# The first stick head's scores and softplus issued beside the last piece of the input projection

## The diff under test

The three parts of the first stick head's scores, and the transpose of the modulation columns, are issued before the last of the 14 projection pieces and no longer behind it. ScalarE runs that head's three exp and log pairs ahead of the copies of the last group. VectorE takes the maximum of each part as soon as it can, but waits for all 28 units before it writes the split, since the split's region is an operand of the last piece. For the first softmax head the wait for all units is replaced: the first block of scores waits for bank 0's copy, the second for bank 1's, and the wait for all comes behind them.

```diff
--- before.py
+++ after.py
@@ -688,25 +688,29 @@
                     ins = act.activation(gateT[:, r, :], src, ACT.Exp, scale=-1.0)
                 ins.then_inc(S["unit_ready"], 1)
 
+            def exp_clamped(h, n):
+                act.wait_ge(S["clamped"], 3 * h + n + 1)
+                act.activation(sp_part[n], sp_part[n], ACT.Exp).then_inc(S["sp_exp"], 1)
+
+            def log_one(h, n):
+                act.wait_ge(S["sp_exp"], 3 * h + n + 1)
+                act.activation(sp_part[n], sp_part[n], ACT.Ln, bias=1.0).then_inc(S["sp_log"], 1)
+
             for m in range(1, 4):
                 win_high(m)
             for g in range(len(GROUP_COLS)):
                 if 2 * g + 4 < WIN_PIECES:
                     win_high(2 * g + 4)
+                if g == SV:
+                    for n in range(3):
+                        exp_clamped(0, n)
+                        log_one(0, n)
                 for r in range(4):
                     unit_out(4 * g + r)
                 if g == 0:
                     forget_log()
                 if 2 * g + 5 < WIN_PIECES:
                     win_high(2 * g + 5)
-
-            def exp_clamped(h, n):
-                act.wait_ge(S["clamped"], 3 * h + n + 1)
-                act.activation(sp_part[n], sp_part[n], ACT.Exp).then_inc(S["sp_exp"], 1)
-
-            def log_one(h, n):
-                act.wait_ge(S["sp_exp"], 3 * h + n + 1)
-                act.activation(sp_part[n], sp_part[n], ACT.Ln, bias=1.0).then_inc(S["sp_log"], 1)
 
             def stick(h, n):
                 act.wait_ge(S["r_ready"], 3 * h + n + 1)
@@ -763,12 +767,9 @@
                 second = h >= 2 and h % 2 == 1
                 if second:
                     mean_log(0, pair)
-                exp_clamped(h, 0)
-                log_one(h, 0)
-                exp_clamped(h, 1)
-                log_one(h, 1)
-                exp_clamped(h, 2)
-                log_one(h, 2)
+                for n in range(3 if h else 0):
+                    exp_clamped(h, n)
+                    log_one(h, n)
                 if second:
                     mean_exp(0, pair)
                 prob_exp(h, 0)
@@ -914,9 +915,27 @@
                     ins = pe.matmul(out, lhs[a], rhs[b], start=first and n == 0, stop=last and n == 2)
                 return ins
 
+            def stick_scores(h, n):
+                rows, t = head_place(h)
+                if h:
+                    pe.wait_ge(S["stick_ready"], 3 * (h - 1) + n + 1)
+                for i in ((2, 3), (1,), (0,))[n]:
+                    bank, at = Z_AT[i]
+
+                    pe.matmul(ps[:, bank, at:at + P], ident_b[:], mask_sb[:], start=(i != 3), stop=False,
+                              skip_group_check=True)
+                    ins = pe.matmul(ps[:, bank, at:at + (TB - i) * P], ks[rows, t, i * P:(i + 1) * P],
+                                    qs[rows, t, i * P:T], start=False, stop=True, skip_group_check=True)
+                ins.then_inc(S["z_ready"], 1)
+
             for m in range(WIN_PIECES):
 
                 g, part = divmod(m, 2)
+                if m == WIN_PIECES - 1:
+                    pe.wait_ge(S["mod_ready"], 7)
+                    pe.transpose(ps[0:N_ROWS * KT, 7, 0:P], modc[:], ident[:]).then_inc(S["rows_turned"], 1)
+                    for n in range(3):
+                        stick_scores(0, n)
                 if m in MOD_BEFORE:
                     mod_column(MOD_BEFORE[m])
                 pe.wait_ge(S["front_freed"], FRONT_AT["win", m] + 1)
@@ -947,24 +966,6 @@
                                         stop=(t == KT - 1))
                     ins.then_inc(S["f_up"], 1)
 
-            pe.wait_ge(S["mod_ready"], 7)
-            pe.transpose(ps[0:N_ROWS * KT, 7, 0:P], modc[:], ident[:]).then_inc(S["rows_turned"], 1)
-
-
-
-            def stick_scores(h, n):
-                rows, t = head_place(h)
-                if h:
-                    pe.wait_ge(S["stick_ready"], 3 * (h - 1) + n + 1)
-                for i in ((2, 3), (1,), (0,))[n]:
-                    bank, at = Z_AT[i]
-
-                    pe.matmul(ps[:, bank, at:at + P], ident_b[:], mask_sb[:], start=(i != 3), stop=False,
-                              skip_group_check=True)
-                    ins = pe.matmul(ps[:, bank, at:at + (TB - i) * P], ks[rows, t, i * P:(i + 1) * P],
-                                    qs[rows, t, i * P:T], start=False, stop=True, skip_group_check=True)
-                ins.then_inc(S["z_ready"], 1)
-
             def fox_scores(h, b):
                 rows, t = head_place(h)
                 n = 4 * h + b
@@ -1048,15 +1049,19 @@
             pe.wait_ge(S["f_ready"], 1)
             pe.wait_ge(S["mod_ready"], 6)
             for h in range(HEADS):
-                for n in range(3):
+                for n in range(3 if h else 0):
                     stick_scores(h, n)
-                if h == 0:
-                    pe.wait_ge(S["unit_ready"], UNITS)
                 if h == HEADS - 1:
                     pe.wait_ge(S["z_ready"], 3 * HEADS)
                     pe.nop().then_inc(S["qk_dead"], 1)
+                if h == 0:
+                    pe.wait_ge(S["unit_ready"], UNITS - 3)
                 fox_scores(h, 0)
+                if h == 0:
+                    pe.wait_ge(S["unit_ready"], UNITS - 2)
                 fox_scores(h, 1)
+                if h == 0:
+                    pe.wait_ge(S["unit_ready"], UNITS)
                 if h:
                     stick_values(h - 1)
                     fox_values(h - 1)
@@ -1367,6 +1372,7 @@
                 dve.reciprocal(gateT[:, r, :], gateT[:, r, :]).then_inc(S["gate_ready"], 1)
             dve.wait_ge(S["rows_turned"], 1)
             dve.tensor_copy(mod_rows, ps[0:N_ROWS * KT, 7, 0:P]).then_inc(S["rows_copied"], 1)
+            dve.wait_ge(S["front_freed"], len(FRONT))
 
             def clamp(h, n):
 
@@ -1378,6 +1384,8 @@
                 dve.wait_ge(S["sp_log"], 3 * h + n + 1)
                 step(dve.tensor_tensor(sp_part[n], z_part[n], sp_part[n], ALU.max))
 
+                if h == 0:
+                    dve.wait_ge(S["unit_done"], UNITS)
                 step(dve.tensor_copy(sp_split_part[n][0], sp_part[n]))
                 dve.tensor_tensor(sp_split_part[n][1], sp_part[n], as_f32(sp_split_part[n][0]), ALU.subtract
                                   ).then_inc(S["sp_ready"], 1)
```

## What the kernel has to compute

```python
proj = u @ w_in                      # (512, 1024) @ (1024, 3592)
fq, fk, fv, fgate, fforget, sq, sk, sv = jnp.split(proj, SPLIT_POINTS, axis=-1)
# softmax head: F = cumsum(log_sigmoid(fforget + b))
logits = q @ k.T * scale + (F[:, None] - F[None, :])
p = softmax(where(s <= t, logits, -inf)); o_fox = p @ v
# stick-breaking head
z = q @ k.T * scale
log_beta = log_sigmoid(z)
log_keep = where(s < t, log_sigmoid(-z), 0.0)
later = cumsum(log_keep, reverse=True) - log_keep
w = where(s < t, exp(log_beta + later), 0.0); o_sb = w @ v
# then: RMS norm per head, output gate on the fox heads, o @ w_out, layer norm,
# grouped mixture of experts (SwiGLU), layer norm
```

## Where the time went without the edit

| what | value |
|---|---|
| time, median of 3 runs | 1106.83 us (1105.36 to 1108.53) |
| profiled execution, its own time | 1103.43 us |
| span of the profiled execution | 1101.7 us |
| PE busy | 1012.3 us (92%) |
| DVE busy | 832.0 us (76%) |
| ACT busy | 580.3 us (53%) |
| POOL busy | 123.2 us (11%) |
| mean granted clock of TensorE | 0.945 |

### Profiler output for the unedited kernel

The page is one execution under the profiler, slowest core; times in us unless marked ns, Lnnn a source line. Parts: engine busy times, 40 slices in busy tenths (PEclk is TensorE's granted clock), DMA queues, the critical chain, the costliest instruction groups (busy, mean ns, idle before and its releaser), DMA issues.

```text
span 1101.7 us, 12809 instructions
## 1 busy us (share of the span) xinstructions
PE 1012.3 (92%) x4512; PEld 791.5 (72%) x4520; DVE 832.0 (76%) x726; ACT 580.3 (53%) x480; POOL 123.2 (11%) x136
## 2 busy tenths in 40 slices
PE   2599999999999997299999999999999999999975
PEld 2468888655555686278888888888888888888842
DVE  5679616065766355778999999999999999999966
ACT  0432221144455314066777777777777777777700
POOL 2300000111011244100000000000000000000012
PEclk9699999978899997599999999999999999999988
DMA  9888602121101524489999999999999999999715
GB/s 350 335 310 305 230 1 77 36 118 39 39 1 59 166 103 134 153 333 350 375 389 412 383 392 382 381 402 382 393 382 389 412 383 392 392 380 412 279 59 208
DMA packets 81771, 295.21 MB, mean 268 GB/s; under 512 B 6096, under 2 KB 6192, under 8 KB 81744
## 3 DMA queue, kind: packets, MB, share of 16 engines
q1 hardware_dynamic: 73216, 267.96, 63.8%
q0 software_dynamic: 4832, 17.41, 4.5%
q10 hardware_dynamic: 3696, 9.48, 2.2%
HBM read 277.50 MB, written 17.33 MB: 268 GB/s over the span
## 4 chain that ended last, share of the span: by engine, by line
PE 85%; DVE 7%; DMA 3%; issue 2%; ACT 1%; POOL 1%; SPq 1%; POOLq 0%; DVEq 0%; ACTq 0%
PE ps L914 69%; PE ps L1184 3%; PE ps L964 2%; PE ps L1044 2%; PE ps L979 2%; DMA RAW_f<-in_w_mod_dram 2%; PE ps L1001 1%; PE ps L1031 1%; PE ps L898 1%; PE ps L1029 1%; PE ps L989 1%; DMA RA_f<-u_rows,row_now 1%; DVE RG_f L1276 1%; PE ps L946 1%; PE ps L1011 1%
## 5 line engine op out<-in xcount | busy, mean ns | idle before, releaser
L914 PE MATMUL ps<-SPLIT_f32r,RE_f32r 128*128 128x512 f32 x2576 | 614.0, 393 | 8.2 <-DVE RE_f32r L1647 8.2
L914 PEld LDWEIGHTS ps<-SPLIT_f32r,RE_f32r 128*128 128x128 f32 x2576 | 484.7, 189 | 108.8 <-issue 6.0
L1627 DVE TENSOR_TENSOR SPLIT_f32r<-RAW_f,SPLIT_f32r 128x2048 fp32r<-128x2048 f32 x204 | 464.3, 2290 | 51.0 <-ACT SPLIT_f32r L812 47.5
L812 ACT ACTIVATE SPLIT_f32r<-RAW_f 128x2048 fp32r<-128x2048 f32 x204 | 391.3, 1920 | 158.3 <-PE ps L914 157.6
L914 PE MATMUL ps<-RA_f32r,SPLIT_f32r 128*128 128x512 f32 x320 | 102.3, 398 | 3.7 <-DVE RQ_f L1311 3.7
L914 PEld LDWEIGHTS ps<-RA_f32r,SPLIT_f32r 128*128 128x128 f32 x320 | 61.4, 192 | 17.9 <-ACT RQ_f L649 4.0
L641 ACT ACTIVATE SPLIT_f32r<-RAW_f 128x2048 fp32r<-128x2048 f32 x14 | 26.7, 1910 | 76.6 <-DMA RAW_f<-in_w_in_dram 53.0
L914 PE MATMUL ps<-RE_f32r,SPLIT_f32r 128*128 128x512 f32 x160 | 63.3, 396 | 0.0
L582 POOL COPY row_now<-row_idx 128x1 int32 (+1 forms) x17 | 7.9, 464 | 483.5 <-PE ps L1184 483.5
L1286 DVE TENSOR_TENSOR SPLIT_f32r<-RAW_f,SPLIT_f32r 128x2048 fp32r<-128x2048 f32 x12 | 27.5, 2292 | 40.1 <-ACT SPLIT_f32r L641 38.9
L1276 DVE SCALAR_TENSOR_TENSOR RG_f<-RAW_f,cond,RG_f 128x1024 f32<-128x1024 f32 x42 | 53.9, 1284 | 5.0 <-DMA RAW_f<-in_w_mod_dram 2.4
(11 more groups left out here) (243 smaller groups left out, 886.8 us busy)
## 6 DMA issues: line engine op xcount, KB each, us to landing
RAW_f<-in_w_gate_dram SPq DMA_DIRECT2D x68, 1024.0 KB, 7.1
RAW_f<-in_w_up_dram SPq DMA_DIRECT2D x68, 1024.0 KB, 7.4
RAW_f<-in_w_down_dram SPq DMA_DIRECT2D x68, 1024.0 KB, 7.0
RAW_f<-in_w_mod_dram SPq DMA_DIRECT2D x24, 1024.0 KB, 7.8
RAW_f<-in_w_in_dram SPq DMA_DIRECT2D x14, 1024.0 KB, 7.0
expert_rows<-RA_f ACTq DMA_DIRECT2D x18, 512.0 KB, 6.8
RQ_f<-in_x_dram SPq DMA_DIRECT2D x2, 2048.0 KB, 11.3
RAW_f<-in_w_out_dram SPq DMA_DIRECT2D x4, 1024.0 KB, 5.0
```

The lines of the kernel that those rows point to most:

```text
L812: act.activation(split_piece(n0 % SPLIT_SLOTS, 0), raw_piece(n0 % RAW_SLOTS), ACT.Copy).then_inc(S["split_h"], 1)
L914: ins = pe.matmul(out, lhs[a], rhs[b], start=first and n == 0, stop=last and n == 2)
L1627: dve.tensor_tensor(split_piece(n0 % SPLIT_SLOTS, 1), raw_piece(n0 % RAW_SLOTS), as_f32(split_piece(n0 % SPLIT_SLOTS, 0)), ALU.subtract).t ...
```

## Expected

TensorE was taken as nearly always the limit, except at the seam between projection and heads. Stall 2.9 us plus clock 2.8 us, with the moved scores neutral, summed to 5.7 us, giving 1101.1 us, range 1097.0 to 1106.0.

## Measured

New time over old: 0.9932, so faster.

The changed kernel took 1099.03 us (median of 8 runs, 1094.28 to 1102.26), the kernel before beside it 1106.47 us (8 runs, 1102.46 to 1108.53). The ratio is 0.9932, 95% interval 0.9911 to 0.9954: faster by 0.7%. It lies inside the predicted range of 1097.0 to 1106.0 us.

The account below looks back on a forecast made before the run.

Parts of the forecast that it names:

- Scores moved, neutral: Seam before the heads: about 3.6 us of scores move ahead of the last projection piece, which ends 3.6 us later; neutral.
- The stall, 2.9 us: TensorE's wait for the first split softplus: clamp, exp and log run beside the last piece, saving 2.9 of 3.29 us.
- The clock, 2.8 us as half of 5.4: Head 0, suffix sums to next head's scores: without the gap the clock may stay up, worth up to 5.4 us; 2.8 counted.
- 2.3 us late: Head 0's softmax waits for GpSimd's mean matrices, said to come about 2.3 us behind the last matmul.
- The other side: Heads 1 and 2: low clock shifts there and lasts longer, costing 5.4 us against 2.9 won, 1109.3 us; slower given 0.06.

## Afterwards

### Why the prediction was right, and which of its terms were off

The main cause of the measured 7.4 us (1106.47 to 1099.03 us) is that the split softplus of the first stick head is ready when TensorE wants it, so that its stall of 3.29 us at the seam between projection and heads is gone, and that fewer matmuls behind it run at the lower clock level. The profile shows the first suffix sum at 218.21 us in place of 221.65. That it is the softplus and not the scores is shown by a kernel in which the scores alone stayed ahead of the last projection piece while exp and log went back behind the mean matrices: its stall was 3.59 us in both of its profiles, and its median over 22 runs was 1104.4 us, against 1105.8 before and 1098.5 for the changed kernel.

**Scores moved, neutral: right as far as the traces go.** The prediction took the 3.6 us of small matmuls as only moved, since TensorE has no idle time beside the projection. The last projection matmul indeed ended at 216.7 us in place of 213.1. In the kernel with that part alone the stretch from the end of projection and scores to head 1 was 17.43 and 17.16 us, against 17.05 before. Its first set of ten runs had a median of 1101.29 us against 1105.74 (ratio 0.9971, interval 0.9949 to 0.9993), its second of twelve 1105.08 against 1105.81 (0.9994, 0.9974 to 1.0014), so a gain of 1 to 2 us isn't excluded; no row shows one.

**The stall, 2.9 us: right in mechanism, a little small.** The first suffix sum came 4.90 us behind the end of projection and scores before (221.65 - 216.75) and 1.53 us after (218.21 - 216.68), so 3.37 us go. The prediction named GpSimd's mean matrices as what held exp back for 5.06 us, and a run bore that out beyond what the prediction made of it: moving only that wait in the kernel before, with no overlap at all, cut the stall to 0.70 us and took 1102.06 us against 1105.74. About half of the gain is thus a wait that stood too early in ScalarE's order. The rest, 3.5 us between medians of 12 and 14 runs whose ranges overlap, is put down to the overlap by difference alone.

**The clock, 2.8 us as half of 5.4: a bet, and it left out the new waits.** The prediction compared the part of head 0 from its first suffix sum to head 1's scores with the like part of head 1, which takes 6.7 us at full clock. That part of head 0 took 12.15 us before. It took 11.28 us (218.21 to 229.49) in one execution of the changed kernel and 9.70 us (220.41 to 230.11) in the other, so 0.9 or 2.5 us were won where 2.8 were put. Of what it took above head 1's 6.7 us, before was 5.5 us of slow matmuls and no wait. After, in the execution of 9.70 us, the clock stayed up and all 3.0 us were waits; in the other the same waits stood beside 1.6 us of slow matmuls. The slow matmuls alone thus gave back 3.9 or 5.5 us, and the new waits took 3.0 of that away. The fall of the clock isn't shown to follow from the stall either: with only the mean matrices' wait moved it came about 0.7 us behind a stall of 0.70 us and lasted 10 us.

**The step that was missing: new waits inside head 0.** One, for the mean matrices, the prediction had named (2.3 us late) but not put into its sum; it costs about 1.0 us, 0.48 of it as an idle stretch (with the other wait gone that part of head 0 took 7.7 us). The other it did not see: GpSimd's first subtraction for the output weights, which reads and writes SBUF while VectorE does the same for the split. In the kernel before they met too:

```profile
223.81 2.34 POOL L514 TENSOR_TENSOR SPLIT_f32r<-RAW_f,SPLIT_f32r 128x1024 fp32r<-128x1024 f32 x1 [3.97 <-ACT SPLIT_f32r L756]
224.21 2.23 DVE L1381 CAST RE_f32r<-RAW_f 128x512 fp32r<-128x512 f32 x1
...
227.53 0.33 PE L975 MATMUL ps<-mask_fox,ident_b 128*128 128x128 bf16 x1
227.55 0.15 PEld L977 LDWEIGHTS ps<-f_split,head_sel 128*128 128x128 bf16 x1
...
228.22 2.07 PE L979 MATMUL ps<-RQ_f 64*128 64x512 f32 x2 [0.36 <-issue]
```

There this cost VectorE 1.8 us in a cast (2.23 us where the like takes 0.43), but TensorE was still busy, with matmuls at the lower clock level, and did not wait. The 0.36 us that stand as idle at 228.22 are a matmul whose record is missing: its weight load stands at 227.55. After, with those matmuls done sooner, the same collision ended in 1.96 us of idle TensorE. With GpSimd held back until the split was ready, VectorE's subtraction took 0.69 us in place of 2.73, the stall was gone, the clock stayed at its upper level up to 250 us, and the kernel took 1094.91 us.

**The other side.** The prediction's way to a slower kernel was that the low clock only moves into the later heads and lasts longer. In the second execution of the changed kernel it did move there:

```profile
249.39 0.22 PE L925 MATMUL ps<-mask_sb,ident_b 128*128 128x128 bf16 x1
...
268.09 0.22 PE L925 MATMUL ps<-mask_sb,ident_b 128*128 128x128 bf16 x1
...
234.00:240.00 6.00, 6.00 (x13) 3.10 (x13) 5.51 (x12) 2.34 (x5) 0.00 (x0) 0.50 0.00 0
```

Head 1, from its first mask matmul (230.11 us) to head 2's (249.39), took 19.28 us where it took 16.12 before, but head 2 took 18.70 where it took 21.94. In sum it did not last longer: the mean granted clock of the whole run rose from 0.944 (average of 43 executions) to 0.952 (14).

**The sum.** 5.7 us were forecast and 7.4 measured (7.2 between the medians of all runs, 1105.8 and 1098.5). The stretch to head 1 gives 4.2 us in one execution of the changed kernel (3.37 and 0.87) and 5.8 in the other (3.37 and 2.45). That 5.7 lies so near the second is in part luck: the slow matmuls gave back more than was put for them, and the waits that the sum left out took it away again. Where the remaining 1.4 to 3 us come from is not settled. In the profiled pair head 7 starts 4.27 us sooner, as much as head 1, so nothing was won between them. In the second execution 2.8 us more were won behind head 1 (3.69 us sooner at head 1, 6.5 us in the span). The executions of before had the low level for 123 us on average and those after for 106 us (twice the span times one minus the mean clock), while 205 to 250 us held 3.6 to 9.9 us of that difference; some of the rest falls where TensorE idles and costs nothing. One profiled pair alone would have said 4.05 us.

### What to carry to other kernels

When an engine's stall is traced to a wait, ask first whether the wait is where the data needs it: one line moved in ScalarE's order gave about half of what the reordering of three engines gave (3.7 of 7.2 us). When a stall ahead of a stage goes, look for the collisions that slow matmuls used to cover, for they become the next stall. And where TensorE's clock takes part, one profile shows the waits but not the time, and an idle stretch in it can be a matmul whose record is missing: compare the waits between traces and the medians between sets of runs.

### What the runs showed of the hardware

A VectorE operation between SBUF operands that began while a GpSimd subtraction was running was held up until that one ended. In the changed kernel GpSimd's subtraction ran from 220.98 to 223.59 us; VectorE's, begun at 221.41, ended at 224.14, 0.55 us behind it, though alone it takes 0.69. Where VectorE began first, GpSimd bore more of it: beside GpSimd's two copies, begun at 219.37 us, a cast of VectorE begun at 219.24 took 0.41 us in place of 0.36 and the subtraction behind it 0.63 in place of 0.56, while the copies took 1.20 us in place of 0.75. VectorE's operations on PSUM were not held: with GpSimd held back, its subtraction ran from 221.50 to 223.85 us, and beside it a row maximum from PSUM took 0.69 us:

```profile
223.13 0.69 DVE L1397 TENSOR_REDUCE nmax<-ps 128x1 f32<-128x512 f32 x1 [0.79 <-PE ps L982]
```

The Trainium skill, "SBUF — State Buffer", section "SBUF: two separate sides", says that VectorE and GpSimd share a pair of ports that the one to start first holds for its whole instruction while the other blocks. The trace agrees: 2.73 us in place of 0.69, with the end 0.55 us behind GpSimd's.

With the same stalls in the same places, to 0.01 us, the clock fell at other moments and for other lengths: after the stall of 1.96 us it fell about 226 us in one execution (0.50 from 226 to 229 us), right behind the stall's end at 225.81, and in the other only in head 1, about 233.7 us, 5.7 us behind it. The Trainium skill, "TensorE: Matmul & The Clock Gate", Part 1, section "What's actually happening", says that the monitor behind the clock runs free of the kernel, so that the point at which the clock changes early in a kernel varies. In this case it varies inside the kernel too: 24 and 13.5 us of low clock went with one and the same stall of 3.59 us. That the monitor's own phase is the reason here, no run shows.
